# Gated up projection kept in PSUM, and a new order of the SBUF slots

### Which function is being tuned?

```python
def conv_gated_ffn(x, w_up, conv_w, conv_b, w_down):
    h = x @ w_up                       # 1024 -> 2 * 2816
    h = causal depthwise conv of width 3 over the tokens (conv_w) + conv_b
    g, u = jnp.split(h, 2, axis=-1)
    return (jax.nn.silu(g) * u) @ w_down   # 2816 -> 1024

h = h + mix(rms_norm(h, norm_mix_g[layer]))
h = h + conv_gated_ffn(rms_norm(h, norm_ffn_g[layer]), ...)
```

### What does the change do?

The scaled product is written back into its PSUM bank; the last tap of the value half and the gated product go to PSUM banks 6, 4 and 5; `acc` shrinks to three slots, `sc` and `prod` go. A matmul bank is given back after the last tap and no longer after the scaling. ScalarE rounds the next weights after the last-tap activation and no longer before it. The down stage uses banks 7, 0, 1 and the gate projection bank 2. In SBUF the two halves of `x` are placed after the small tensors, right before the ring (before: `rs`, `ssum`, `rscol` and `wf` lay between them, 4,896 bytes); in the first block two 4-byte columns move from behind `x1` to ahead of it.

```diff
 class Norms:
-    def __init__(self, c, st, place, x):
-        self.c, self.x = c, x
+    def __init__(self, c, st, place):
+        self.c = c
         self.rs, self.ssum, self.col = place("rs", [P, T]), place("ssum", [P, T]), place("rscol", [P, TT])
+        self.x = [place(f"x_{n}", [P, DC, T], F32R) for n in ("high", "low")]
 class Up:  tensor
                 if j >= 2:
-                    pe.wait_ge(self.evac, self.nth(j - 2, v) + 1)
+                    pe.wait_ge(self.tap0, self.nth(j - 2, v) + 1)
+    def sum(self, j, v):
+        return self.buf["acc"][:, 2 if v else j % 2, :]
 class Up:  scalar
-                ring.round(act, self.j0 + 2 * j + v + 3)
                 act.wait_ge(self.evac, n + 1)
...
-                nc.scalar.activation(acc[:, 2 * b + v, :], sc[:, v, :], ACT.Identity, bias=c.param[:, at:at + 1],
-                                     scale=self.weight(j, v, 2)).then_inc(self.based, 1)
+                nc.scalar.activation(self.sum(j, v), c.bank(2 * (j % 2) + v), ACT.Identity,
+                                     bias=c.param[:, at:at + 1], scale=self.weight(j, v, 2)).then_inc(self.based, 1)
+                ring.round(act, self.j0 + 2 * j + v + 3)
...
-            nc.scalar.copy(hid[:, j, :], prod[:, b, :]).then_inc(self.out_high, 1)
+            nc.scalar.copy(hid[:, j, :], c.bank(4 + j % 2)).then_inc(self.out_high, 1)
 class Up:  vector
-                nc.vector.tensor_tensor(sc[:, v, :], c.bank(2 * b + v), rs[:, :], ALU.mult).then_inc(self.evac, 1)
-                y = acc[:, 2 * b + v, :]
+                raw, y = c.bank(2 * (j % 2) + v), self.sum(j, v)
+                nc.vector.tensor_tensor(raw, raw, rs[:, :], ALU.mult).then_inc(self.evac, 1)
                 dve.wait_ge(self.based, n + 1)
-                nc.vector.scalar_tensor_tensor(out=y[:, 1:T], in0=sc[:, v, 0:T - 1], scalar=self.weight(j, v, 1),
+                nc.vector.scalar_tensor_tensor(out=y[:, 1:T], in0=raw[:, 0:T - 1], scalar=self.weight(j, v, 1),
                                                in1=y[:, 1:T], op0=ALU.mult, op1=ALU.add).then_inc(self.tap1, 1)
                 dve.wait_ge(self.tap1, n + 1)
-                nc.vector.scalar_tensor_tensor(out=y[:, 2:T], in0=sc[:, v, 0:T - 2], scalar=self.weight(j, v, 0),
-                                               in1=y[:, 2:T], op0=ALU.mult, op1=ALU.add).then_inc(self.tap0, 1)
+                if v:
+                    emit_wait(dve, self.multiplied, jj)
+                    nc.vector.tensor_copy(c.ps[:, 6, 0:2], y[:, 0:2])
+                nc.vector.scalar_tensor_tensor(out=(c.bank(6) if v else y)[:, 2:T], in0=raw[:, 0:T - 2],
+                                               scalar=self.weight(j, v, 0), in1=y[:, 2:T], op0=ALU.mult,
+                                               op1=ALU.add).then_inc(self.tap0, 1)
...
-            nc.vector.tensor_tensor(prod[:, b, :], acc[:, 2 * b, :], acc[:, 2 * b + 1, :], ALU.mult)\
+            nc.vector.tensor_tensor(c.bank(4 + j % 2), self.sum(j, 0), c.bank(6), ALU.mult)\
               .then_inc(self.multiplied, 1)
             dve.wait_ge(self.out_high, jj + 1)
-            nc.vector.tensor_tensor(buf["hid_low"][:, j, :], prod[:, b, :], buf["hid_high"][:, j, :].bitcast(F32),
+            nc.vector.tensor_tensor(buf["hid_low"][:, j, :], c.bank(4 + j % 2), buf["hid_high"][:, j, :].bitcast(F32),
                                     ALU.subtract).then_inc(self.done, 1)
 def second_half(c):
         keep = Place(nc, nc.sbuf_base)
-        x = [keep(f"x_{n}", [P, DC, T], F32R) for n in ("high", "low")]
-        norms = Norms(c, st, keep, x)
         wf = {n: keep(n, [P, DC, 8], F32 if n == "wf" else F32R) for n in ("wf", "wfh", "wfl")}
+        norms = Norms(c, st, keep)
+        x = norms.x
 def build(nc, a):
             with ExitStack() as inner:
+                c.qgain, c.neglam = tensors(inner, ("qgain", [P, 1], F32), ("neglam", [P, 1], F32))
                 x = parts(inner, "x1", DC)
-                c.qgain, c.neglam = tensors(inner, ("qgain", [P, 1], F32), ("neglam", [P, 1], F32))
                 wt = Weights(c, inner, "diff")
```

More of the change, by code:

```diff
@@ L2077, with __init__ @@
 class Back:
-    def __init__(self, c, ring, j0, pieces, norms, k, gain, sqt, src, done, base=0):
+    def __init__(self, c, ring, j0, pieces, norms, k, gain, sqt, src, banks, done=None, base=0,
+                 taps=None):
         self.c, self.ring, self.j0, self.pieces, self.norms, self.k = c, ring, j0, pieces, norms, k
-        self.gain, self.sqt, self.src, self.done, self.base = gain, sqt, src, done, base
+        self.gain, self.sqt, self.src, self.banks, self.done, self.base = gain, sqt, src, banks, done, base
+        self.taps = taps
     def job(self, m, a):
@@ L2088, in bank @@
     def bank(self, m):
-        return self.c.bank(4 + m % 3)
+        return self.c.bank(self.banks[m % 3])
     def scalar(self, act):
@@ L2118, in tensor @@
             emit_wait(pe, self.norms.added, 8 * self.k + m - 2)
+            if m == 1 and self.taps:
+                pe.wait_ge(self.taps, 2 * self.base + 2 * FC)
             at = 0
@@ L2152, in tensor @@
                 if j >= 2:
-                    pe.wait_ge(self.evac, self.nth(j - 2, v) + 1)
+                    pe.wait_ge(self.tap0, self.nth(j - 2, v) + 1)
                 if j == 0 and v == 0:
                     ready = lambda pe, kx: pe.wait_ge(self.norms.xlow, 8 * self.k + kx + 1)
-                    ring.multiply(pe, i, bank, self.norms.x, [(n, n) for n in range(6)], True, False, ready)
-                    mm = ring.multiply(pe, i, bank, self.norms.x, [(n, n) for n in (6, 7)], False, True, ready)
+                    mm = ring.multiply(pe, i, bank, self.norms.x, [(n, n) for n in range(DC)], True, True, ready)
                     ring.done(mm, i)
@@ L2166, in gpsimd @@
             self.ring.rest(pool, self.j0 + n + 3)
+    def sum(self, j, v):
+        return self.buf["acc"][:, 2 if v else j % 2, :]
     def scalar(self, act):
-        c, nc, buf, ring = self.c, self.c.nc, self.buf, self.ring
-        acc, sc, prod, hid = buf["acc"], buf["sc"], buf["prod"], buf["hid_high"]
+        c, nc, ring, hid = self.c, self.c.nc, self.ring, self.buf["hid_high"]
         self.norms.invert(act, self.k)
         for j in range(FC):
-            b = j % 2
+            jj = FC * self.layer + j
             for v in range(2):
                 n = self.nth(j, v)
-                ring.round(act, self.j0 + 2 * j + v + 3)
[L2177 to L2181, removed]
-                nc.scalar.activation(acc[:, 2 * b + v, :], sc[:, v, :], ACT.Identity, bias=c.param[:, at:at + 1],
-                                     scale=self.weight(j, v, 2)).then_inc(self.based, 1)
+                act.wait_ge(self.evac, n + 1)
+                if v:
+                    emit_wait(act, self.tap0, n - 1)
+                else:
+                    emit_wait(act, self.multiplied, jj - 1)
+                at = self.cb + j + v * FC
+                nc.scalar.activation(self.sum(j, v), c.bank(2 * (j % 2) + v), ACT.Identity,
+                                     bias=c.param[:, at:at + 1], scale=self.weight(j, v, 2)).then_inc(self.based, 1)
+                ring.round(act, self.j0 + 2 * j + v + 3)
                 if v == 0:
                     act.wait_ge(self.tap0, n + 1)
-                    nc.scalar.activation(acc[:, 2 * b, :], acc[:, 2 * b, :], ACT.Silu).then_inc(self.gated, 1)
-            act.wait_ge(self.multiplied, FC * self.layer + j + 1)
-            nc.scalar.copy(hid[:, j, :], prod[:, b, :]).then_inc(self.out_high, 1)
+                    nc.scalar.activation(self.sum(j, 0), self.sum(j, 0), ACT.Silu).then_inc(self.gated, 1)
+            act.wait_ge(self.multiplied, jj + 1)
+            nc.scalar.copy(hid[:, j, :], c.bank(4 + j % 2)).then_inc(self.out_high, 1)
         nc.scalar.preload_act_table_set(LN_EXP)
@@ L2192, in vector @@
         c, nc, buf, ring, rs = self.c, self.c.nc, self.buf, self.ring, self.norms.rs
-        acc, sc, prod = buf["acc"], buf["sc"], buf["prod"]
         dve.wait_ge(self.norms.inverted, self.k + 1)
         for j in range(FC):
-            b = j % 2
+            jj = FC * self.layer + j
             for v in range(2):
                 n = self.nth(j, v)
+                raw, y = c.bank(2 * (j % 2) + v), self.sum(j, v)
                 ring.wait_used(dve, self.j0 + 2 * j + v)
-                if j >= 1:
-                    dve.wait_ge(self.tap0, self.nth(j - 1, v) + 1)
-                    dve.wait_ge(self.based, self.nth(j - 1, v) + 1)
-                nc.vector.tensor_tensor(sc[:, v, :], c.bank(2 * b + v), rs[:, :], ALU.mult).then_inc(self.evac, 1)
-                y = acc[:, 2 * b + v, :]
+                nc.vector.tensor_tensor(raw, raw, rs[:, :], ALU.mult).then_inc(self.evac, 1)
@@ L2211, in vector @@
-            jj = FC * self.layer + j
+                if v:
+                    emit_wait(dve, self.multiplied, jj)
[3 more added lines that the diff above has]
```

(25 more changed lines are left out.)

### What did one profiled run look like?

How to read it: one execution, slowest core, us unless ns; L and a number is a source line. 1 busy time by engine, 2 the same in 40 slices (tenths; PEclk the granted TensorE clock), 3 DMA queues, 4 the chain that set the end, 5 groups by cost and what they waited for, 6 DMA issues and landing times.

```text
span 2064.8 us, 24444 instructions
## 1 busy us (share of the span) xinstructions
PE 1850.2 (90%) x8322; PEld 1440.7 (70%) x8322; DVE 1166.8 (57%) x1778; ACT 921.8 (45%) x1578; POOL 785.5 (38%) x415
## 2 busy tenths in 40 slices
PE   3999967469999949999999999999999999999996
PEld 1677645457777736766778887778777788887784
DVE  3333343269999935886456666622335566776312
ACT  3455542057877733443444444432345544344321
POOL 2222110146667633223334444354343344444441
PEclk8999978579999969999999999999999999999998
DMA  4222111189999752211122222233331122222331
GB/s 153 76 71 71 41 41 43 42 325 356 367 363 361 291 185 73 77 58 59 62 72 92 92 92 92 87 103 98 112 131 53 48 96 92 91 87 90 101 95 59
DMA packets 67985, 252.82 MB, mean 122 GB/s; under 512 B 12961, under 2 KB 16162, under 8 KB 55354
## 3 DMA queue, kind: packets, MB, share of 16 engines
q1 hardware_dynamic: 62682, 243.26, 34.1%
q0 software_dynamic: 5216, 8.42, 1.1%
HBM read 248.47 MB, written 15.29 MB: 128 GB/s over the span
## 4 chain that ended last, share of the span: by engine, by line
PE 26%; DVE 16%; ACT 9%; issue 3%; POOL 0%; DVEq 0%; ACTq 0%
DVE acc L2206 9%; PE ps L195 7%; PE ps L197 7%; PE ps L196 7%; ACT acc L2182 3%; DVE acc L2209 3%; ACT ring_wh L1545 2%; DVE prod L2216 1%; DVE sc L2203 1%; ACT hid_high L2188 1%; PE ps L1784 1%; PE ps L1797 1%; PE ps L1807 1%; ACT prob L1917 1%; PE ps L1835 0%
## 5 line engine op out<-in xcount | busy, mean ns | idle before, releaser
L1553 POOL TENSOR_TENSOR ring_wl<-ring_w,ring_wh 128x1024 fp32r<-128x1024 f32 (+1 forms) x197 | 466.8, 2372 | 777.5 <-ACT ring_wh L1545 777.5
L195 PE MATMUL ps<-x_high,ring_wh 128*128 128x512 f32 x1064 | 430.3, 404 | 2.9 <-POOL ring_wl L1553 2.9
L197 PE MATMUL ps<-x_high,ring_wl 128*128 128x512 f32 x1064 | 422.0, 397 | 0.0
L196 PE MATMUL ps<-x_low,ring_wh 128*128 128x512 f32 x1064 | 421.9, 397 | 0.0
L1545 ACT CAST ring_wh<-ring_w 128x1024 fp32r<-128x1024 f32 (+1 forms) x197 | 201.3, 1027 | 193.9 <-PE ps L197 179.8
L195 PEld LDWEIGHTS ps<-x_high,ring_wh 128*128 128x128 f32 x1064 | 200.7, 189 | 63.9 <-issue 16.3
L2206 DVE SCALAR_TENSOR_TENSOR acc<-sc,param,acc 128x511 f32<-128x511 f32 x88 | 177.5, 2017 | 116.0 <-ACT acc L2182 116.0
L196 PEld LDWEIGHTS ps<-x_low,ring_wh 128*128 128x128 f32 x1064 | 200.8, 189 | 48.4 <-issue 2.4
L197 PEld LDWEIGHTS ps<-x_high,ring_wl 128*128 128x128 f32 x1064 | 200.6, 189 | 48.6
L195 PE MATMUL ps<-hid_high,ring_wh 128*128 128x512 f32 x352 | 137.6, 391 | 5.2 <-POOL ring_wl L1553 5.2
L196 PE MATMUL ps<-hid_low,ring_wh 128*128 128x512 f32 x352 | 137.0, 389 | 0.0
(11 more groups left out here) (319 smaller groups left out, 3505.1 us busy)
## 6 DMA issues: line engine op xcount, KB each, us to landing
ring_w<-in_w_ff_up SPq DMA_DIRECT2D x88, 512.0 KB, 3.5
moe_wg<-in_w_gate SPq DMA_DIRECT2D x32, 1024.0 KB, 7.6
moe_wu<-in_w_up SPq DMA_DIRECT2D x32, 1024.0 KB, 8.0
moe_wd<-in_w_down SPq DMA_DIRECT2D x32, 1024.0 KB, 8.1
ring_w<-in_w_ff_down SPq DMA_DIRECT2D x32, 448.0 KB, 3.3
diff_w<-in_w_da SPq DMA_DIRECT2D x24, 512.0 KB, 5.5
ring_w<-in_w_ff_down SPq DMA_DIRECT2D x16, 512.0 KB, 3.5
ring_w<-in_w_rel SPq DMA_DIRECT2D x12, 512.0 KB, 3.5
```

The source lines that it names most:

```text
L195: mm(out, wh, xh, start=start, stop=False)
L196: mm(out, wh, xl, start=False, stop=False)
L197: return mm(out, wl, xh, start=False, stop=stop)
L1553: self.c.nc.gpsimd.tensor_tensor(self.low[s][:, 0:k, :], self.slab[s][:, 0:k, :], self.high[s][:, 0:k, :].bitcast(F32), ALU.subtract).then ...
```

### What were the times without the change?

| what | value |
|---|---|
| time, median of three runs | 2071.91 us |
| the profiled execution's own time | 2066.64 us |
| its span | 2064.8 us |
| TensorE matmul busy | 1850.2 us (90%) |
| VectorE, ScalarE, GpSimd busy | 1166.8, 921.8, 785.5 us |
| matmuls that stream `x` against ring weights (second block) | 3 x 1064, of these 2112 in the two up stages |
| matmuls that stream `x` against `diff` weights (first block) | 3 x 192 |
| 1085 to 1310 us, in the first up stage | PE 224.28 of 225 us, VectorE 157.50, granted clock 1.00 |
| 760 to 1030 us, attention of layer 0 | PE 252.15 of 270 us, granted clock 0.96 |
| 80 to 200 us, attention of the first block | PE 116.58 of 120 us, granted clock 1.00 |
| all waits of TensorE for `ring_wl` of GpSimd | 8.8 us, 15 times, the longest 2.6 us |

### Faster or slower?

Change in run time: -1.7%.

The kernel after takes 2036.0 us (median of four runs, 2035.45 to 2038.59), the kernel before, timed beside it, 2070.77 us (2069.28 to 2072.44): ratio 0.9834, 95% interval 0.9817 to 0.9851. Between the two profiled executions the span falls by 2064.8 - 2033.8 = 31.0 us; the profiled execution of before (2066.64 us) lay 4 us under its median, and what follows accounts for the 31.0.

A forecast was written before the change was run, and what follows sets the result against it. It took TensorE to bound the up stage (224.28 of 225 us busy). Faster up-stage matmuls 13 us, other matmuls 7 and late weights 2 sum to 22 us, from 2071.9 to 2050 us, range 2041 to 2066.

The forecast's parts named there:

- the matmul step: Up stages: matmuls against `x` lose the 6.2 ns price of the offset, over 2112 matmuls 13.1 us.
- the other matmuls: 1080 others against the ring and 576 of the first block: 10.3 us, counted as 7, TensorE not always being the limit.
- the interplay: Up stage: faster VectorE alone buys almost nothing, a faster matmul alone would run into VectorE; the change does both.
- the lag still just hides: Up stage: loop of 11.61 us per pair against 11.2 us of matmuls, yet TensorE does not wait for the last split product.
- late weights give back 2 us: End of the up stage: late weights, part of 8.8 us of waits, may give back 2 us.
- the forecast's 20: Whole kernel: 13 us from up-stage matmuls plus 7 us from the other matmuls, without the 2 us of late weights.
- what shortens the loop: VectorE, up stage: L2206 falls from 2.28 towards 0.75 us, two per pair; loop drops to about 9 us, under 10.9.
- a possible delay: Slower case: step stays, PSUM operands and later rounding delay weights or banks 0.3 us per pair, 13 us; slower 0.06.

### Why was the prediction right in its parts and too small in its sum?

**Main cause.** The 31.0 us between the two spans are 14.0 us of faster matmuls in the two up stages, 11.2 us of waits for late weights that vanished in the up and down stages, and 5.8 us of faster matmuls elsewhere (1.8 in each attention, and 2.2 in the first block, where kernels with the same step differ by up to 2.6 us). With the new SBUF places alone the kernel took 2063.55 us against 2068.99, with the PSUM operands and the moved rounding alone 2055.89; together 2036.0. The gains of the parts, 5.4 and 13.1 us, do not add up to the whole, because the faster matmul pays in the up stage only once the loop beside it, in which VectorE and ScalarE serve one pair (gate and value, 48 matmuls) after another, is shorter.

**Right: the matmul step.** The prediction read 6.2 ns per matmul as the price of an 800-byte offset between `x` and the ring's weights and counted 13.1 us for it in the up stages. The step from one matmul's start to the next went from 0.2333 to 0.2267 us, and a wait-free up stage from 247.0 to 240.0 us, 14.0 us in both. With 64 bytes put between `x` and the ring, and nothing else, the step was 0.233 us again and the kernel took 2053.77 us. The 7 us counted for the other matmuls were 5.8.

**Right: the interplay.** It said that a faster matmul alone would run into VectorE. With the new places alone the loop stayed at 11.63 us per pair, TensorE's listed waits for weights grew from 7.3 to 16.0 us, and an up stage went from 249.3 to 248.7 us only.

**Wrong: "the lag still just hides", so that a shorter loop alone buys almost nothing and late weights give back 2 us.** This term was mis-sized; it measured 11.2 us. The prediction compared 11.61 us per pair of the VectorE and ScalarE loop with 11.2 us of matmuls, and then looked for the lag only where the split products are used. But ScalarE rounds the weights of the jobs ahead in that same loop, so the lag used up the ring's lead. For 16 of the 22 pairs nothing showed; from 1263 us TensorE was held up once in each pair, by the 0.4 us that the loop lagged. In the down stage it stood 2.56 us for one weight slot: ScalarE, late by then, had a table load of 1.28 us to do from 1340.00 us, 13.2 us into that stage, and only then rounded that slot, with GpSimd's subtraction behind it. After the change the same table load began 4.8 us into the stage and TensorE did not wait. With the rounding moved behind the activation, one line and nothing else, the kernel took 2056.76 us against 2068.99: the waits were gone, 11.2 us in the up and down stages. Adding these 11.2 us in place of 2 to the forecast's 20 gives 31, the change of the span. The clue was on the page: the chain that ended last went through VectorE and ScalarE for 25% of the span, at a TensorE 90% busy. That share does not say how much a shorter loop buys; here it bought 11.2 us.

**Wrong in part: what shortens the loop.** The prediction gave the PSUM operands the credit and counted the moved rounding only as a possible delay. They do cut the first tap from 1.77 and 2.28 to 0.75 us, but with the moved rounding and the new places, and every operand of VectorE left in SBUF, the kernel took 2035.64 us, the same as the whole change. With the PSUM operands, the new places and the rounding back ahead of the activation it took 2037.02. Either edit suffices: the loop need only stay under the 10.9 us of 48 matmuls. The moved rounding alone leaves it at 10.3 us; with the PSUM operands as well VectorE waits over 2 us in each pair, which is slack and not time.

**Why the first tap was slow.** Before, GpSimd was already at work when a tap began at 1208.48 us, and the tap ended at 1210.76:

```profile
1207.81 2.40 POOL L1553 TENSOR_TENSOR ring_wl<-ring_w,ring_wh 128x1024 fp32r<-128x1024 f32 x1 [3.01 <-ACT ring_wh L1545]
```

The same form took 0.75 us where GpSimd started after it, and with one operand in PSUM it took 0.75 us inside GpSimd's work. Where VectorE had started first, GpSimd was the one to take longer: with the rounding moved and nothing else, its subtractions began during VectorE's second tap and took 2.80 us in place of 2.40. The Trainium skill, page "SBUF — State Buffer", section "Who interferes with whom", says that a VectorE instruction with two SBUF inputs contends with a GpSimd instruction that reads SBUF, that the order of issue decides which of the two blocks, and that a VectorE instruction with at most one SBUF input, outside the two-port modes, does not contend. The trace agrees: 2.28 us against 0.75 for the tap, 2.80 against 2.40 for the subtraction.

**Not settled.** The medians lie 34.8 us apart, the profiled spans 31.0. The upper end of the interval of the ratio, 0.9851 x 2070.77 = 2039.9 us, or 30.9 us faster, just takes that in. No stage of the traces holds the rest; the profiled execution of before was itself 4.1 us under its median.

### What carries over to other kernels?

When two engines run a loop beside a nearly full third, compare the loop's length per round with the third's work per round, and follow every product of the loop, prefetched weights too, to where it is awaited; a lag of 0.4 us in each of 22 rounds does not show as idle time until the buffers' lead is gone. Before moving operands between memories, try the order of the loop: here one moved line did as much as the PSUM rewrite. And look at the distance in SBUF between what a matmul streams and its weights: 64 bytes off cost 6.6 ns in each matmul. In the up stages the cure paid only after the loop beside them was short.

### What did the hardware show unexpectedly?

- The step of a 512-column matmul depended on where its two operands lie relative to each other: 0.2267 us where the two tensors start a multiple of 4,096 bytes apart, 0.233 us at 800 and at 64 bytes off. Inside the tensors each next chunk streams from 2,048 bytes further on and takes weights from 512 bytes further on, so the single matmuls that step at 0.2267 us lie at every multiple of 512 bytes. The output projection of the first block, half of whose weight slots lie 2,048 bytes off, also steps at 0.227 us. Which smaller multiples would do was not tried.
- Of VectorE's instructions with two operands in SBUF and GpSimd's subtraction, the one that started second took longer. With the rounding moved alone, all 69 subtractions looked at in the two up stages (1090 to 1290 and 1690 to 1880 us) began during VectorE's second tap and took 2.8 us in place of 2.40, also the 34 that met no product; the product, which began during the subtraction, went from 0.69 to 2.71 us.
